# First branch's attention scores computed in three fp32r passes over halves of q and k

### What does this kernel compute?

```python
q, k, v, f = split of rmsnorm(x) @ w_in          # 8 heads of 64 columns each
F = cumsum(log_sigmoid(f + bias))                # over the tokens, per head
logits[h,q,s] = (q . k) * 64**-0.5 + F[q] - F[s] # causal: s <= q
y = softmax(logits) @ v
```

### Which lines change?

q and k of branch A are stored as a half rounded to fp32r (`q_hi`, `k_hi`, by ACT, from the same PSUM bank) and a rest (`qk_lo`, by DVE: the bank times the scale, less the half). The bank is free when DVE's part is done. The scores of branch A become hi x hi + hi x lo + lo x hi, each pass a pair of fp32r matmuls over the two heads, accumulated in PSUM. DVE's part stands among the evacuations at the end of a segment for the pairs 1 to 3; for the pair 0 it stands in `pre`, q's behind u = 1, k's behind u = 4. The two ACT copies write the rounded halves where `q` and `k` lay; the rests lie in a region of the branch outputs of B, unused at that time.

```diff
+            def split_scores(c, s, n):
+
+                queries, keys = (q_hi[c % 2], q_lo[c % 2]), (k_hi[c % 2], k_lo[c % 2])
+                for at, (a, b) in enumerate(((0, 0), (0, 1), (1, 0))):
+                    for hh in range(2):
+                        half = slice(HEAD_DIM * hh, HEAD_DIM * (hh + 1))
+                        last = nc.tensor.matmul(scores[:, hh, 0:n], queries[a][half, s * P:(s + 1) * P], keys[b][half, 0:n],
+                                                start=(at == 0), stop=(at == 2))
+                return last
...
-                        for hh in range(2):
+                        if name == "A":
+                            split_scores(c, s, n)
+                        for hh in range(2 * (name != "A")):
...
                 elif kind == "q":
-                    src, done = result(key)
-                    nc.scalar.activation(qT[prod[2] % 2], src, ACT.Copy, scale=QK_SCALE).then_inc(done, 1)
+                    src, _ = result(key)
+                    nc.scalar.activation(q_hi[prod[2] % 2], src, ACT.Copy, scale=QK_SCALE).then_inc(qk_hi, 1)
...
+                elif kind in ("q", "k") and prod[1] == "A":
+                    src, done = result(key)
+                    scale, hi, lo = (QK_SCALE, q_hi, q_lo) if kind == "q" else (1.0, k_hi, k_lo)
+                    dve.wait_ge(qk_hi, 2 * (l * PAIRS + prod[2]) + 1 + (kind == "k"))
+                    nc.vector.scalar_tensor_tensor(out=lo[prod[2] % 2], in0=src, scalar=scale, in1=hi[prod[2] % 2],
+                                                   op0=ALU.mult, op1=ALU.subtract).then_inc(done, 1)
...
+                    if u == 1:
+                        evacuate((l, "q", "A", 0))
+                    if u == 4:
+                        evacuate((l, "k", "A", 0))
```

More of the change, by code:

```diff
@@ L422, in build_program @@
         v_flat = [v_all[:, n, :] for n in range(2)]
+        q_hi_all, k_hi_all = region("q_hi", Q_AT, 2, F32R), region("k_hi", K_AT, 2, F32R)
+        q_hi, k_hi = [q_hi_all[:, n, :] for n in range(2)], [k_hi_all[:, n, :] for n in range(2)]
+        qk_lo_all = region("qk_lo", Y_AT + 2 * PAIRS, 4, F32R)
+        q_lo, k_lo = [qk_lo_all[:, n, :] for n in range(2)], [qk_lo_all[:, 2 + n, :] for n in range(2)]
         kB, kI, kD, vt, vD_flat = (region(name, at)[:, 0, :] for name, at in (
@@ L669, in build_program @@
         late_h, LATE_H = x_final, KC
+        qk_hi, CQ_TAPS = cq_taps, 2 * DEPTH * PAIRS
         GN_STEPS, TOPK_OPS = 5, 2 * (TOPK // 8)
@@ L1735, in evacuate @@
                 elif kind == "q":
-                    src, done = result(key)
-                    nc.scalar.activation(qT[prod[2] % 2], src, ACT.Copy, scale=QK_SCALE).then_inc(done, 1)
+                    src, _ = result(key)
+                    nc.scalar.activation(q_hi[prod[2] % 2], src, ACT.Copy, scale=QK_SCALE).then_inc(qk_hi, 1)
                 elif kind == "k":
-                    src, done = result(key)
-                    nc.scalar.activation(kT[prod[2] % 2], src, ACT.Copy).then_inc(done, 1)
+                    src, _ = result(key)
+                    nc.scalar.activation(k_hi[prod[2] % 2], src, ACT.Copy).then_inc(qk_hi, 1)
                 elif kind in ("v", "tok"):
@@ L2786, in _ @@
                     src, done = result((TAIL, "qkv", c, j))
-                    dve.wait_ge(cq_taps, c * 2 + j + 1)
+                    dve.wait_ge(cq_taps, CQ_TAPS + c * 2 + j + 1)
                     u = cv[:, c, first + 1:first + n]
```

### What did one profiled run look like?

The page is one execution under the profiler, slowest core; times in us unless marked ns, Lnnn a source line. Parts: engine busy times, 40 slices in busy tenths (PEclk is TensorE's granted clock), DMA queues, the critical chain, the costliest instruction groups (busy, mean ns, idle before and its releaser), DMA issues.

```text
span 2927.7 us, 40955 instructions
## 1 busy us (share of the span) xinstructions
PE 2885.3 (99%) x16266; PEld 2296.9 (78%) x16266; DVE 1555.5 (53%) x3005; ACT 750.2 (26%) x1581; POOL 1598.3 (55%) x1111
## 2 busy tenths in 40 slices
PE   9999999999999999999999999999999999999997
PEld 6777777788888887777778788888888787788886
DVE  6663452357786137633523377882252777766601
ACT  5343331212211023343321122111132322311110
POOL 5444455567555664444555575556534544666665
PEclk9999999999999999999999999999999999999999
DMA  5444444446776555444444456775534001355553
GB/s 217 146 140 144 151 144 166 165 159 207 259 257 233 189 166 180 143 135 148 156 159 165 156 198 239 271 255 186 181 116 144 30 3 52 130 200 188 198 190 136
DMA packets 133278, 490.45 MB, mean 168 GB/s; under 512 B 14928, under 2 KB 15056, under 8 KB 132192
## 3 DMA queue, kind: packets, MB, share of 16 engines
q1 hardware_dynamic: 71168, 262.62, 27.1%
q0 software_dynamic: 60480, 220.23, 21.0%
q10 hardware_dynamic: 1440, 4.99, 0.4%
HBM read 485.65 MB, written 2.13 MB: 167 GB/s over the span
## 4 chain that ended last, share of the span: by engine, by line
PE 75%; issue 10%; POOL 9%; DVE 4%; DMA 1%; ACT 1%; SPq 0%; POOLq 0%; DVEq 0%; ACTq 0%
PE dense L894 20%; PE dense L896 19%; PE dense L895 19%; POOL raw_lo L3150 6%; PE scores L894 2%; PE scores L896 2%; PE scores L895 2%; PE O L1192 1%; POOL weights_hi L3136 1%; PE scores L1124 1%; PE scores L1178 1%; PE turned L1448 1%; PE O L1158 1%; PE turned L1460 1%; PE turned L1146 1%
## 5 line engine op out<-in xcount | busy, mean ns | idle before, releaser
L3150 POOL TENSOR_TENSOR raw_lo<-raw,weights_hi 128x1024 fp32r<-128x1024 f32 x420 | 1011.4, 2408 | 44.6 <-DMA weights_hi<-stream 35.1
L894 PE MATMUL dense<-h_hi,weights_hi 128*128 128x512 f32 x2096 | 834.6, 398 | 3.5 <-POOL raw_lo L3150 1.8
L3136 POOL DMA_DIRECT2D weights_hi<-stream x420 | 243.9, 581 | 1086.7 <-PE dense L896 977.1
L896 PE MATMUL dense<-h_hi,raw_lo 128*128 128x512 f32 x2096 | 817.8, 390 | 0.0
L895 PE MATMUL dense<-h_lo,weights_hi 128*128 128x512 f32 x2096 | 816.2, 389 | 0.0
L894 PEld LDWEIGHTS dense<-h_hi,weights_hi 128*128 128x128 f32 x2096 | 393.5, 188 | 109.5 <-issue 24.7
L896 PEld LDWEIGHTS dense<-h_hi,raw_lo 128*128 128x128 f32 x2096 | 393.4, 188 | 84.9
L895 PEld LDWEIGHTS dense<-h_lo,weights_hi 128*128 128x128 f32 x2096 | 394.2, 188 | 76.4
L894 PE MATMUL dense<-hidden_hi,weights_hi 128*128 128x512 f32 x528 | 205.7, 390 | 0.7 <-POOL raw_lo L3150 0.7
L896 PE MATMUL dense<-hidden_hi,raw_lo 128*128 128x512 f32 x528 | 205.4, 389 | 0.0
L895 PE MATMUL dense<-hidden_lo,weights_hi 128*128 128x512 f32 x528 | 205.4, 389 | 0.0
(11 more groups left out here) (505 smaller groups left out, 4650.8 us busy)
## 6 DMA issues: line engine op xcount, KB each, us to landing
raw<-stream SPq DMA_DIRECT2D x427, 512.0 KB, 3.4
weights_hi<-stream POOLq DMA_DIRECT2D x420, 512.0 KB, 4.5
ada_w<-ada SPq DMA_DIRECT2D x48, 512.0 KB, 5.3
decays<-stream ACTq DMA_DIRECT2D x8, 512.0 KB, 4.2
gates<-f_scratch SPq DMA_DIRECT2D x2, 1536.0 KB, 9.4
x<-x_in SPq DMA_DIRECT2D x2, 1024.0 KB, 6.9
cond_rows<-cond SPq DMA_DIRECT2D x2, 1024.0 KB, 6.6
out<-x SPq DMA_DIRECT2D x4, 512.0 KB, 2.7
```

Source lines behind the costliest of these rows:

```text
L894: nc.tensor.matmul(to, wh, xh, start=first, stop=False)
L896: return nc.tensor.matmul(to, wl, xh, start=False, stop=final)
L3136: nc.gpsimd.dma_start(w_hi(w), stream[DENSE.items[DENSE.weight_list[w]]]).then_inc(hi_landed[s], 16)
L3150: nc.gpsimd.tensor_tensor(lo, src, hi, ALU.subtract).then_inc(weights_lo, 1)
```

### How fast was the old version?

| what | value |
|---|---|
| median of 3 runs | 2934.31 us (2932.38 to 2934.74) |
| the profiled execution's own time | 2929.55 us |
| its span, first to last instruction | 2927.7 us |
| PE busy | 2885.3 us, 99% |
| VectorE (DVE) busy | 1555.5 us, 53% |
| ScalarE (ACT) busy | 750.2 us, 26% |
| GpSimd (POOL) busy | 1598.3 us, 55% |
| mean granted TensorE clock | 0.995 of full |

### What did the forecast say?

PE, busy in 99% of the span, was taken as the bound. Terms -1.8 + 0 + 7.4 + 6.0 = +11.6 us on a 2934.31 us median gave 2945.9 us, range 2936 to 2952 us, at chance 0.50.

### Did it help?

The edit hardly moved the run time (+0.33%).

Nine runs of the changed kernel gave a median of 2937.81 us (2936.15 to 2945.75), nine of the kernel before 2930.80 us (2928.16 to 2934.74). The ratio is 1.0033, with a 95% interval of 1.0024 to 1.0041: 0.33% slower, 9.7 us (7.0 to 12.0), where 11.6 us was forecast. The two medians themselves lie 7.0 us apart. The profiled execution took 2940.50 us, with a span of 2938.7 us.

A forecast was written before the change was run, and what follows sets the result against it.

The forecast's parts named there:

- Part 1: Score matmuls of A on PE: three fp32r passes gain 0.3 us a turn in six turns, -1.8 us.
- Part 2: Rests in the turns of A: 11 us of added DVE work stays hidden, 0 us.
- Part 3: Rest of the first q in `pre`: PE waits 3.7 and 3.6 us for its bank behind DVE's held products, +7.4 us.
- Rival (b): At v's first block in `pre`: DVE's products run at 0.48 us each, no wait, not slower, 2932.5 us; chance 0.12.
- Part 4: Behind the two waits in `pre`: the granted clock falls in both layers, 3 us each, +6 us.
- Rival (a): In `pre`: the waits come but the clock stays, 2939.9 us, or falls in one layer, 2942.9 us; chance 0.22.
- (c): Score matmuls of A: the heads run one after the other in fp32r, +13 us, 2960.7 us; chance 0.09.
- (d): Score matmuls of A: passes each as slow as plain fp32, 34 us more; chance 0.07 together with other cases.

The follow-up runs named there:

- e1: Changed kernel with DVE's rest of the first q behind u = 0 in place of u = 1; ratio to the kernel before 0.9994.
- e5: Changed kernel with the rest of the first q behind u = 0 and plain fp32 scores, DVE's 16 instructions kept; ratio to the kernel before 0.9999.
- e2: Changed kernel with the rest of the first q between DVE's two products of u = 1; ratio to the kernel before 0.9996.
- e4: Changed kernel with the Relu outputs of u = 1 in PSUM, so DVE's two products have one PSUM input; ratio to the kernel before 0.9990.
- e3: Changed kernel with 22 unread products of 384 columns on PE between u = 2's scores and v's first block; ratio to the kernel before 1.0024.
- e6: Changed kernel with plain fp32 scores again, DVE's 16 instructions kept and the first q's rest behind u = 1; ratio to the kernel before 1.0032.

### Why was the prediction right?

The direction, the chain of cause and most terms held; the total was 2 us too high.

- **Part 1, the passes (-1.8 us).** e1 against e5 shows -1.72 us, both layers together. The groups are 0.48, 0.55, 0.72 and 0.90 us against the 0.53, 0.57, 0.72 and 0.89 that I summed from the earlier trace rows; the 128-wide one was nearer to my second reading, in which the last pass counts only its columns. That the last turn of A gives its gain back holds: from its first scores to those of B it takes 26.12 us in the changed kernel (178.51 to 204.63) and 26.15 before (173.37 to 199.52), while the three turns ahead of it gain 0.86 us together (layer 0). The wait listed at its end grew by only 0.1 us; the rest went where the list shows no wait.
- **Part 2, hidden in the turns of A (0 us).** Shown by e5. One sign that I had named did not come: DVE's busy time was to grow by 11 us and grew by 6.5. The 16 instructions do take 11.0 us, but DVE is busy for less elsewhere: among others the 16 instructions that write `gained_lo`, which the change does not touch, take 3.5 us less (51.3 to 47.8). All of one shape, they last from 0.74 to 4.5 us each, so DVE's busy time does not follow from counting instructions.
- **Part 3, the waits (+7.4 us).** 3.75 and 3.53 us, 7.3 in all. e1, e2 and e4 take them away or shorten them, each in a different way. Rival (b), no wait, needed DVE's products at 0.48 us each; e4 built exactly that, and landed at 0.9990.
- **Part 4, the clock (+6 us).** This is the term that was mis-sized. Both falls came, but one lasted 6.8 and the other 3.4 us, and I had given both the 6.7 us of the fall in the earlier trace rows with 0.7 us of it in the wait. In layer 0 1.5 us of the fall lay in the wait (56.6 to 58.1), in layer 1 none. The two cost 2.3 and 1.6 us, 3.9 in place of 6.0. With that the sum is -1.8 + 7.3 + 3.9 = +9.4 us, beside the +9.2 us of the last mark (1256.56 - 1247.32) and the +9.7 us of the ratio. Rival (a), the clock stays, is what e3 shows. The premise that the clock stands a wait of 1.9 us was luck of the execution I had read: the same wait stands in all nine kernels, and in e1 and e4 the clock fell behind it for 3.4 us. In e1:

```profile
2478.89 1.17 PE L1601 MATMUL scores<-const,o 128*128 128x128 f32 x8 [1.86 <-DVE o L3027]
...
2480.20:2483.60 3.40, 3.40 (x10) 2.63 (x9) 3.40 (x6) 1.74 (x3) 0.00 (x0) 0.50 0.00 0
```

- **Rivals (c) and (d),** the heads one after the other and passes as slow as plain fp32, are out by the score groups.
- The sum of the profiled execution was shifted to the median of three runs, 2934.31 us. The median of nine is 2930.80, so 3.5 us of the 8 us between 2945.9 and 2937.81 came with that base. On the base of nine the forecast would read 2942.4 us, (a) 2936.4 and (a) with one fall 2939.4: the measured 2937.81 lies between the last two. The time alone could not have told the forecast from its nearest rival; the rows of the clock and e3 do.

The length of a fall is not fixed by the wait: the changed kernel had the long one in layer 0, e6 in layer 1, with waits of 3.5 to 3.75 us. In these four, the falls that began inside the wait lasted 6.8 us, and those that began 0.5 to 0.7 us behind its end 3.4 us. What sets the moment is left open.

### What carries over to other kernels?

Where an evacuation moves from an engine with time to one with a queue, read what stands ahead of it on the new engine and who takes the bank next, not the engine's busy share: here DVE was at 53% and cost 11 us at a single spot of the program, passed once in each layer. A saving of 0.2 us a group is soon less than one wait, and a wait of 3.7 us cost half as much again through the clock, while one of 0.8 us cost only itself. Where a wait can't be removed, matmuls whose result nobody reads can save the clock's part, as in e3.

### What did the runs show of the hardware?

- A DVE product with both inputs in SBUF ended, where POOL subtracted beside it, only some 0.3 us behind the subtraction (two of them 4.79 us), and the same product with one input in PSUM was not held (1.00 us for both). The record of the second product begins 0.2 us before that of the subtraction (54.59 and 54.82 before the change), and yet it was the product that was held; times on POOL are rough. In e4 a DVE instruction with a single input in SBUF was held as well: the TENSOR_SCALAR at 55.38 took 2.02 us where such a one took 0.41 us, and ended at 57.40, 0.2 us behind POOL's subtraction (54.78 + 2.40). The prediction, which counted only instructions with two inputs in SBUF as held, did not cover this.
- fp32r matmuls on 64 rows run in pairs like the plain ones (a pair of 512 columns every 0.24 us). At 128 columns three passes cost 0.48 us and plain fp32 0.42, at 512 columns 0.90 and 1.06, so in this kernel the split pays only from 256 columns on (0.55 against 0.64).
- The granted clock fell in or behind waits of 3.5 to 3.75 us in all four cases in which PE was idle in them, and in neither of the two in which it was busy there (e3). It did not fall behind the waits of 0.8 and 0.6 us in e2. Between these, the wait of 1.86 us for DVE's `o` had a fall behind it in two of nine executions.
